# Weight loads, the w_down cast, B's divisions and merge loads placed otherwise in an eight-core hybrid encoder layer

**Trace summary.** One profiled execution on the slowest core, in us unless ns is written; L12 is line 12 of the kernel. 1 busy time (PEld: TensorE's weight loads), 2 busy tenths in 40 slices (PEclk: granted clock), 3 DMA queues, 4 the chain that ended last, 5 costly groups with the idle time before them and its releaser, 6 DMA issues.

```text
span 2561.3 us, 43591 instructions; the slowest of 8 cores (2539.9 to 2561.3 us)
## 1 busy us (share of the span) xinstructions
PE 2464.6 (96%) x14006; PEld 1180.0 (46%) x14268; DVE 1314.9 (51%) x2102; ACT 1099.1 (43%) x1936; POOL 406.1 (16%) x452
## 2 busy tenths in 40 slices
PE   6998899999999999999998999999999999999999
PEld 3553344444444445554554444444444444444444
DVE  4775568887555446555665888741322213122231
ACT  5785677777676764465553111130211202021120
POOL 2221000000000012233333766600000000000000
PEclk9999999999999999999999999999999999999999
DMA  7779765554344577658687999892020211202010
GB/s 168 171 184 159 152 137 127 124 124 121 99 117 108 161 219 200 171 192 233 196 260 239 295 320 318 272 304 84 20 74 25 58 42 42 83 9 74 25 41 34
DMA packets 257904, 370.28 MB, mean 145 GB/s; under 512 B 70868, under 2 KB 197076, under 8 KB 252276
## 3 DMA queue, kind: packets, MB, share of 16 engines
q1 hardware_dynamic: 222884, 294.57, 37.5%
q0 software_dynamic: 34800, 72.89, 15.4%
HBM read 274.53 MB, written 148.96 MB: 165 GB/s over the span
## 4 chain that ended last, share of the span: by engine, by line
PE 87%; DMA 6%; issue 2%; ACT 2%; DVE 1%; SPq 0%; POOL 0%; DVEq 0%; ACTq 0%; POOLq 0%
PE p_b L1062 17%; PE p_b L1051 17%; PE p_b L978 15%; PE p_b L1014 11%; PE p_b L1011 6%; PE p_b L1026 6%; PE p_b L852 4%; PE p_b L1038 4%; PE p_b L805 3%; PE p_b L992 2%; DMA sGT<-t_gob 2%; DMA sQB<-t_sst 1%; DMA t_wt<-w_mem_kv 1%; DMA t_wt<-w_in 1%; DMA t_xt<-x 1%
## 5 line engine op out<-in xcount | busy, mean ns | idle before, releaser
L978 PE MATMUL p_b<-t_hT,t_wt 128*128 128x512 bf16 x2063 | 497.9, 382 | 18.9 <-DVE t_sst L1248 10.8
L1062 PE MATMUL p_b<-t_wdn,t_upT 128*128 128x512 bf16 x2007 | 441.2, 379 | 2.2
L1051 PE MATMUL p_b<-t_h2Tt,t_wup 128*128 128x512 bf16 x2007 | 441.0, 379 | 2.2
L1182 ACT ACTIVATE t_rl<-p_b 128x512 f32<-128x512 f32 x256 | 152.8, 597 | 673.7 <-PE p_b L1051 672.0
L1014 PE MATMUL p_b<-t_hT,t_wt 128*128 128x512 bf16 x1480 | 353.8, 383 | 10.1 <-ACT t_tgb L1149 7.2
L978 PEld LDWEIGHTS p_b<-t_hT,t_wt 128*128 128x128 bf16 x2112 | 206.1, 98 | 261.4 <-issue 24.9
L1395 DVE TENSOR_TENSOR t_upT<-t_rl 128x512 bf16<-128x512 f32 x256 | 177.2, 693 | 269.1 <-ACT t_rl L1182 269.1
L1051 PEld LDWEIGHTS p_b<-t_h2Tt,t_wup 128*128 128x128 bf16 x2048 | 200.4, 98 | 241.6
L1062 PEld LDWEIGHTS p_b<-t_wdn,t_upT 128*128 128x128 bf16 x2048 | 200.4, 98 | 241.6
L1401 DVE TENSOR_TENSOR t_x<-p_b,t_x 128x512 f32<-128x512 f32 x64 | 44.3, 692 | 391.9 <-PE p_b L1062 391.9
L1149 ACT ACTIVATE t_tgb<-p_b,t_par 128x512 f32<-128x512 f32 x192 | 132.0, 688 | 199.4 <-PE p_b L1014 183.7
(11 more groups left out here) (106 smaller groups left out, 2635.0 us busy)
## 6 DMA issues: line engine op xcount, KB each, us to landing
sGT<-t_gob POOLq DMA_DIRECT2D x192, 128.0 KB, 3.9
t_gr<-sGT SPq DMA_DIRECT2D x64, 384.0 KB, 10.5
t_xt<-x SPq DMA_DIRECT2D x32, 512.0 KB, 5.9
t_xr<-x SPq DMA_DIRECT2D x32, 512.0 KB, 11.0
y<-t_xr SPq DMA_DIRECT2D x32, 512.0 KB, 10.7
t_x<-y SPq DMA_DIRECT2D x32, 512.0 KB, 4.7
y<-t_x SPq DMA_DIRECT2D x32, 512.0 KB, 2.9
t_wt<-w_in POOLq DMA_DIRECT2D x15, 1024.0 KB, 13.9
```

The source lines that it names most:

```text
L978: h = pe.matmul(bank[b][:, :], lhsT=w[:, kc, u.wcol:u.wcol + 128], rhs=src[:, kc, :], **st)
L1051: h = pe.matmul(bank[b][:, :], lhsT=wup[:, kc, c * 128:(c + 1) * 128], rhs=h2Tt[t % 2][:, kc, :], start=kc == 0, stop=kc == 7)
L1062: h = pe.matmul(bank[b][:, :], lhsT=upT[:, c, s * 128:(s + 1) * 128], rhs=wdn[:, c, half * 512:(half + 1) * 512], start=c == 0, stop=c == 31)
L1182: act.activation(out=rl[n % 2][:], in_=bank[n % 3][:, :], func=AF.Relu).then_inc(s_relu, 1)
```

**Starting point.**

| | us |
|---|---|
| measured times, three runs | 2560.83, 2922.16, 3009.87 (median 2922.16) |
| profiled execution, its own time | 2562.36 |
| its span on the slowest core | 2561.3 |
| TensorE matmul busy | 2464.6 (96%) |
| VectorE, ScalarE, GpSimd busy | 1314.9, 1099.1, 406.1 |
| first merge matmul of TensorE | 1380.78 |
| first up matmul of the MLP | 1673.55 |
| first down matmul of the MLP | 1728.8 |

**Reference program.**

```python
h = rms_norm(x, g_mix);  proj = h @ w_in        # (4096, 1024) @ (1024, 8960), float32
qa, ka, va, qb, kb, vb, qm, gate_logits = split(proj)
oa = banded_attention(rms_norm(qa), rms_norm(ka), va, ..., sink=sink_a)      # A
ob = dilated_attention(rms_norm(qb), rms_norm(kb), vb, ...)                  # B: three head groups, softmax-weighted
mk, mv = split(rms_norm(mem, g_mem) @ w_mem_kv)
om = memory_attention(rms_norm(qm), rms_norm(mk), mv)                        # M
y_br = einsum('nsbc,bcd->nsbd', stack([oa, ob, om]), w_branch)
x = x + sum_b(sigmoid(gate_logits + b_gate) * y_br) @ w_out
x = x + square(relu(rms_norm(x, g_mlp) @ w_up)) @ w_down                     # w_up (1024, 4096), w_down (4096, 1024)
```

**Patch.** Two buffers of their own (`wm`) are given to the memory weights, whose loads are issued at unit 42 and 58 of the projections, and one (`wkv`) to the first weights, with qb0's load at unit 26. The copy of w_down in DRAM is gone: the MLP's four loads of it read the float32 weights and cast them, issued by GpSimd and no longer by SyncE, at the same condition (all of w_out's matmuls done). The remaining late loads start later. B's division is issued as four operations of VectorE, between merge steps. Of the loads at the start of the merge, those of x's rows come between merge steps and no longer ahead of them. Two groups of semaphores become one.

```diff
-    w = {"kv": ("in", C_KA, 256, 0), "qa": ("in", C_QA, 512, 1), "kb0": ("in", C_KB, 512, 2),
-         "mk": ("mem", 0, 512, 0), "mv": ("mem", 512, 512, 1), "qb0": ("in", C_QB, 512, 2),
+    w = {"kv": ("in", C_KA, 256, 3), "qa": ("in", C_QA, 512, 1), "kb0": ("in", C_KB, 512, 2), "mk": ("mem", 0, 512, 4),
+         "mv": ("mem", 512, 512, 5), "qb0": ("in", C_QB, 512, 0), "qm": ("in", C_QM, 512, 1),
...
+        wt.append(place("wkv", [128, 8, 256], BF16, 202))
+        wt += ring("wm", 2, [128, 8, 512], BF16, 106, 8)
...
-        late_p = {25 + 7 * i: i for i in range(36)}
-        late_a = {8 + 18 * i: 36 + i for i in range(6)}
+        late_p = {116 + 12 * i: i for i in range(14)}
+        late_a = {8 + 10 * i: 14 + i for i in range(12)}
+        early_w = {26: "qb0", 42: "mk", 58: "mv"}
...
+            if ui in early_w:
+                put("wload", early_w[ui])
             if ui in late_p:
                 put("late", late_p[ui], "P", ui)
-            if 0 <= ui - mem_end - 4 < 70 and (ui - mem_end - 4) % 7 == 0:
-                put("aload", (ui - mem_end - 4) // 7)
+            if 0 <= ui - mem_end - 34 < 150 and (ui - mem_end - 34) % 15 == 0:
+                put("aload", (ui - mem_end - 34) // 15)
...
-        put("oload", 1)
         for m in (2, 3):
             put("grow", m)
-        put("gload")
-        for j in range(NXR):
-            put("xrow", j)
...
         for m in range(10):
             merge_step()
             if m == 0:
+                put("oload", 1)
                 put("rload", 1, 0)
+            if 1 <= m <= NXR:
+                put("xrow", m - 1)
+            if m == NXR + 1:
+                put("gload")
+            if m >= 6:
+                put("bout", 1, 0, m - 6)
             if m == 9:
-                put("bout", 1, 0)
                 put("bstore", 1, 0)
                 put("rload", 1, 1)
         for j in range(n_rows):
...
             merge_step()
+            if j in (1, 3, 5):
+                put("bout", 1, (j + 1) // 2, 0)
+                put("bout", 1, (j + 1) // 2, 1)
...
             if j in (1, 3, 5):
                 q4 = (j + 1) // 2
-                put("bout", 1, q4)
+                put("bout", 1, q4, 2)
+                put("bout", 1, q4, 3)
...
                 elif kind == "bout":
...
-                    dve.tensor_tensor(out=OTb[:], in0=Nacc[:, :, q4 * 512:(q4 + 1) * 512], in1=Rb[:],
+                    dve.tensor_tensor(out=OTb[:, hh, :], in0=Nacc[:, hh, q4 * 512:(q4 + 1) * 512], in1=Rb[:, hh, :],
                                       op=ALU.mult).then_inc(s_bout, 1)
...
                 elif kind == "late":
...
-                    else:
-                        r0 = 256 * (i - 26)
-                        pool.dma_start(out=WD[r0:r0 + 256, :], in_=w_dn_d[r0:r0 + 256, :]).then_inc(s_late[2], 16)
...
+                elif kind == "dnload":
+                    i, = key
+                    q.wait_ge(s_wa, 64)
+                    pool.dma_start(out=wdn[:, 8 * i:8 * (i + 1), :],
+                                   in_=w_dn_d[1024 * i:1024 * (i + 1), :].rearrange("(c p) n -> p c n", p=128)
+                                   ).then_inc(s_wdn[i], 16)
...
-                elif kind == "dnload":
-                    i, = key
-                    q.wait_ge(s_late[2], 256)
-                    q.wait_ge(s_wa, 64)
-                    sp.dma_start(out=wdn[:, 8 * i:8 * (i + 1), :],
-                                 in_=WD[1024 * i:1024 * (i + 1), :].rearrange("(c p) n -> p c n", p=128)
-                                 ).then_inc(s_wdn[i], 16)
```

More of the change, by code:

```diff
@@ L102, in weight_tables @@
 def weight_tables():
-    w = {"kv": ("in", C_KA, 256, 0), "qa": ("in", C_QA, 512, 1), "kb0": ("in", C_KB, 512, 2),
-         "mk": ("mem", 0, 512, 0), "mv": ("mem", 512, 512, 1), "qb0": ("in", C_QB, 512, 2),
-         "qm": ("in", C_QM, 512, 0), "kb1": ("in", C_KB + 512, 512, 1), "qb1": ("in", C_QB + 512, 512, 2),
-         "kb2": ("in", C_KB + 1024, 512, 0), "qb2": ("in", C_QB + 1024, 512, 1), "vb2": ("in", C_VB + 1024, 512, 2),
-         "vb1": ("in", C_VB + 512, 512, 0), "vb0": ("in", C_VB, 512, 1)}
+    w = {"kv": ("in", C_KA, 256, 3), "qa": ("in", C_QA, 512, 1), "kb0": ("in", C_KB, 512, 2), "mk": ("mem", 0, 512, 4),
+         "mv": ("mem", 512, 512, 5), "qb0": ("in", C_QB, 512, 0), "qm": ("in", C_QM, 512, 1),
+         "kb1": ("in", C_KB + 512, 512, 2), "qb1": ("in", C_QB + 512, 512, 0), "kb2": ("in", C_KB + 1024, 512, 1),
+         "qb2": ("in", C_QB + 1024, 512, 2), "vb2": ("in", C_VB + 1024, 512, 0), "vb1": ("in", C_VB + 512, 512, 1),
+         "vb0": ("in", C_VB, 512, 2)}
     for i in range(6):
@@ L118, in weight_tables @@
         newest[slot] = name
+    nth["mk"] = nth["mv"] = 2
     return w, following, before, nth
@@ L262, in build_program @@
     WOUT = dt_s("sWOUT", [D, D])
-    WD = dt_s("sWD", [4096, D])
     with ExitStack() as es:
@@ L541, in build_program @@
                 tile_t(0, 0, p0, 0, False)
-            b_steps[-1]["post"] += [("bln", 0, q4), ("rstore", 0, q4), ("rload", 0, q4), None, None, None, None, None, ("bout", 0, q4),
-                                    ("bstore", 0, q4)]
+            b_steps[-1]["post"] += [("bln", 0, q4), ("rstore", 0, q4), ("rload", 0, q4), None, None, None, None, None, ("bout", 0, q4, 0),
+                                    ("bout", 0, q4, 1), ("bout", 0, q4, 2), ("bout", 0, q4, 3), ("bstore", 0, q4)]
         for p0 in range(2048, 4096, 256):
@@ L707, in build_program @@
         s_xt = sems("s_xt", NX)
-        s_w = sems("s_w", 3)
+        s_w = sems("s_w", 5)
+        s_w.append(s_w[4])
         s_wh = sems("s_wh", 2)
@@ L715, in build_program @@
         s_stg = sems("s_stg", 2)
-        s_late = sems("s_late", 3)
+        s_late = sems("s_late", 2)
         s_kar, s_watab = sem("s_kar"), sem("s_watab")
@@ L740, in build_program @@
         s_hl = sems("s_hl", 2)
-        s_x4, s_yst = sems("s_x4", 4), sems("s_yst", 4)
+        s_x4 = sems("s_x4", 4)
         s_up, s_relu, s_upt, s_dn, s_fin = (sem("s_" + n) for n in ("up", "relu", "upt", "dn", "fin"))
@@ L1352, in vector_program @@
                 elif kind == "bout":
-                    S2, q4 = key
+                    S2, q4, hh = key
                     t = 4 * S2 + q4
@@ L1398, in vector_program @@
                     x = x4[:, s, half * 512:(half + 1) * 512]
-                    q.wait_ge(s_x4[s], 16 * (t + 1))
+                    q.wait_ge(s_x4[s], 16 * (2 * t + 1))
                     q.wait_ge(s_dn, no[item])
@@ L1436, in gpsimd_program @@
                         pool.dma_start(out=WBR[r0:r0 + 256, :], in_=w_br_d[r0:r0 + 256, :]).then_inc(s_late[1], 16)
-                    elif i < 26:
+                    else:
                         r0 = 256 * (i - 22)
                         pool.dma_start(out=WOUT[r0:r0 + 256, :], in_=w_out_d[r0:r0 + 256, :]).then_inc(s_late[1], 16)
-                    else:
-                        r0 = 256 * (i - 26)
-                        pool.dma_start(out=WD[r0:r0 + 256, :], in_=w_dn_d[r0:r0 + 256, :]).then_inc(s_late[2], 16)
                 elif kind == "xn" and key[0] >= 1:
@@ L1637, in sync_program @@
                         q.wait_ge(s_score, n_am)
-                    q.wait_ge(s_bout, n - 1)
+                    q.wait_ge(s_bout, 4 * (n - 1))
                     q.wait_ge(s_rst, 16 * min(n, 5))
@@ L1642, in sync_program @@
                     S2, q4 = key
-                    q.wait_ge(s_bout, no[item])
+                    q.wait_ge(s_bout, 4 * no[item])
                     sp.dma_start(out=OT[4 * S2 + q4, :, 4:8, :], in_=OTb[:]).then_inc(s_ob, 16)
@@ L1714, in sync_program @@
                     ring_landed(q, s_y3, j + 1)
-                    q.wait_ge(s_yst[s], 16 * t)
+                    q.wait_ge(s_x4[s], 16 * 2 * t)
                     sp.dma_start(out=x4[:, s, :], in_=y_d[128 * j:128 * (j + 1), :]).then_inc(s_x4[s], 16)
@@ L1720, in sync_program @@
                     q.wait_ge(s_fin, 8 * t + 2 * s + 2)
-                    sp.dma_start(out=y_d[128 * j:128 * (j + 1), :], in_=x4[:, s, :]).then_inc(s_yst[s], 16)
-            ring_landed(q, s_yst, n_rows)
+                    sp.dma_start(out=y_d[128 * j:128 * (j + 1), :], in_=x4[:, s, :]).then_inc(s_x4[s], 16)
+            ring_landed(q, s_x4, 2 * n_rows)
             ring_landed(q, s_y3, n_rows)
```

**Estimate beforehand.** The prediction took TensorE to bound the kernel, its matmuls filling 2464.6 of 2561.3 us. Gains of 21 us from idle time and a loss of 17 us waiting for w_down gave 2562 - 21 + 17 = 2558 us, range 2535 to 2585.

**Effect.** Run time stayed within half a per cent, up by 0.41%.

The changed kernel takes 2568.99 us (median of seven runs, 2567.09 to 2570.15). The kernel before, run beside it, took 2557.07 to 2560.83 us. The ratio is 1.0041, with a 95% interval of 1.0026 to 1.0055: 0.4% slower, a small but real loss.

A forecast was written before the change was run, and what follows sets the result against it.

The forecast's parts named there:

- No change to speak of: Whole kernel: 2558 us against 2562, with a chance of 0.87 of staying within 2%.
- TensorE bounds the kernel, and only its 96.7 us of idle time can move.: Whole kernel: matmuls take 2464.6 of 2561.3 us and none is removed, so only 96.7 us of idle time can change.
- The memory weights' own buffers end a wait of 4.4 us.: Memory weights: buffers of their own were to end TensorE's wait of 4.4 us for them.
- Fewer late loads give 6 us.: Early projections: fewer late loads end some 6 of 10.8 us in which Q and K stores hold up VectorE and TensorE.
- 2 for the clock: TensorE's clock, which fell with the waits to be ended: an estimated gain of 2 us more.
- x's rows behind the gate rows give 8 us at the merge's start.: Merge start: x's rows no longer ahead of the gate rows, ending about 8 of 9.8 us of waiting.
- Shorter divisions give 1 us.: B's divisions on VectorE: issued as shorter operations, an estimated gain of about 1 us.
- The casting loads need 50 us of the DMA engines, not 26, and TensorE waits 13 to 17 us.: MLP's w_down loads: about 50 us for 8 MB against 26 in bfloat16; TensorE waits 13 us, 17 with contention and clock.
- the other traffic of the stretch: Between up and down matmuls' starts: w_up's second half, x rows and stores take about 23 us of DMA time.
- one sum with one deadline: Same MLP stretch: 73 us of loads together, against about 60 until the last quarter of w_down is wanted.
- The prediction's way to the other side: MLP: casting loads at two thirds rate, small early gains, wait 50 to 60 us, about 2615 us; slower by over 2%: 0.08.

**Why the prediction was half right, and wrong in its sign.**

The forecast was 2558 us, a sum of -21 and +17 on 2562; the measured time is 2569, with a ratio of 1.0041 (1.0026 to 1.0055). "No change to speak of" held, the sign did not. **The main cause of the outcome: a gain of 22.9 us in the projections, because no late weight load runs in their first part, is eaten by 22.0 us in the MLP's first tile, where w_down's casting loads, issued on a queue of their own, keep w_up and w_down from landing in time; 7.1 us in the merge, from B's division in four pieces between the merge steps, then tip it to slower.** These are stretches of the slowest core; on the others the first is 14.2 to 25.2 us. With w_down's bfloat16 copy and SyncE's loads of it put back, and nothing else, the kernel took 2548.12 us. With the division in one operation too it would take about 2541 us, an estimate from these two figures; no run has both.

The sign failed by three terms of the sum: 8 us forecast as a gain at the merge's start were 0.3, 1 us forecast as a gain from the divisions was a loss of 7.1, and 17 us forecast as a loss in the MLP were 22.0. That is about 21 us to the bad; the early gain, 22.9 us where about 12 were forecast, makes good only half of it.

The steps, one by one:

- *TensorE bounds the kernel, and only its 96.7 us of idle time can move.* It held, but for the clock: at the lower level a matmul takes longer, so that the up and down matmuls' busy time rose by 7.0 us (882.2 to 889.2) beside their 15.0 us of waits.
- *The memory weights' own buffers end a wait of 4.4 us.* The wait is gone, but the buffers aren't needed for it. With the three old buffers and the late loads starting later it is gone too, and A begins at 592.8 to 599.4 us as with the new buffers. With the new buffers and the late loads started early it is gone as well, but A begins as late as before. So either part ends this wait, and only the late loads' start brings the time.
- *Fewer late loads give 6 us.* The cause was right, the size far too small: the whole gain up to attention A is 22.9 us, where the prediction had 4.4 + 6 and part of 2 for the clock. With the late loads back at one per seventh unit from unit 25 on, A begins at 611.7 to 618.2 us again, and the kernel takes 2587 us or more. It is their being early that costs and not their number: all 42, started at unit 116, leave A's start at 594 to 602 us. The prediction read one wait row; but the waits are many and small, on several engines, and the clock falls with them. From 120 to 260 us the DMA share was 0.89 in the kernel before, 0.80 with early loads put back and 0.57 in the changed kernel; TensorE was busy for 127.9, 128.0 and 135.5 us, at a clock of 0.97, 0.96 and 1.00.
- *x's rows behind the gate rows give 8 us at the merge's start.* This did not come: from the first merge to the first w_out matmul it takes 35.8 us, before 36.1. The longest wait for products there is 6.7 us, before 5.9, and its chain now reads

```profile
1366.51 2.25 DMA sRD<-t_Dacc
...
1368.82 0.32 SPq L1655
...
1369.23 11.56 DMA t_gr<-sGT
```

  and in the kernel before

```profile
1388.85 9.68 DMA sRD<-t_Dacc
...
1398.58 0.33 SPq L1640
...
1399.01 7.43 DMA t_gr<-sGT
```

  The gate row stands in SyncE's queue behind the store of B's divisors (sRD) and the load that reads them back. With x's rows gone from ahead of it the store lands in 2.3 us and no longer in 9.7, so that part of the prediction was right. But the gate row, issued 10.8 us after the merge's first matmul, then takes 11.6 us and no longer 7.4: o's 1.5 MB, the divisors' 1 MB, four rows of x with 2 MB and further gate rows are under way with it. It lands 3.3 us earlier than before, counted from the first merge matmul, and the rest of the way to the first w_out matmul takes 2.9 us longer. What the prediction had wrong: x's rows went out of the gate rows' way in the queue, but not off the DMA engines, and the queue still stands for 9.6 us until ScalarE has made the divisors, with the gate rows behind them. No run tried less volume there, or gate rows ahead of the divisors, so which of the two binds stays open.
- *Shorter divisions give 1 us.* **This is the step that failed in sign**: the division costs 7.1 us. In one operation of 2048 elements it took VectorE 2.8 us; in four pieces between the merge's products 6.0 us, in a stretch in which VectorE is busy for about 53 of 60 us. TensorE's waits for the products grew by 3.7 us, and its matmuls took 3.3 us longer, as the clock fell behind waits of 2.04 us. With one operation put back, the stretch from the first w_out to the first up matmul fell from 263.8 to 256.6 us; with the four pieces kept, but one behind the other, to 257.7 us. A piece takes 0.68 us alone; in the merge, beside GpSimd's additions (mostly 1.27 to 1.53 us each), it takes 1.07 to 1.75 us. The Trainium skill, page "SBUF — State Buffer", section "SBUF: two separate sides", says that a VectorE operation with two SBUF inputs and a GpSimd operation that reads SBUF take a shared pair of ports in turns, each for its whole instruction. The traces agree: the pieces, with both inputs in SBUF, are the slow ones, while a product that started at 1430.31 us, which reads one input from PSUM, kept its 0.69 us beside a GpSimd addition that started at 1430.28. That the place of the pieces costs about 6 of the 7 us by this sharing alone is not shown: a pair of pieces also stands ahead of the next products in VectorE's list, and no run parts the two.
- *The casting loads need 50 us of the DMA engines, not 26, and TensorE waits 13 to 17 us.* The estimate of 50 us was good: 53 us measured, and 27 us for the bfloat16 read (the 26 was luck: it was read from the landing time of one quarter). The cost was 22.0 us and not 17: 15.0 us of waits and 7.0 us of clock. **The term that was too small is the other traffic of the stretch**, put at 23 us: it took 38.7% of 80 us, or 31 us, so that the sum is 84 us and not 73. (The two queues' shares sum to 1.05, so packets overlap a little and the 31 may be somewhat high; in the kernel before it was 60 less 27, or 33 us.) And more of the wait fell where the prediction did not look, on w_up (9.6 us) and not on w_down (5.4 us); over the eight cores 8.4 to 9.8 and 4.6 to 10.4. It treated the stretch as one sum with one deadline, the last quarter of w_down. But w_up's second half is wanted 28 us after the tile begins, and it now shares the engines with four loads that GpSimd issues all at once, the first of them 2.3 us ahead of it. With a bfloat16 copy and the same issuer, w_up is late by 9.6 us all the same on the slowest core. w_up's landing went from 15.3 us to 37.5 us beside those bfloat16 loads. The Trainium skill, page "DMA: Bandwidth & Descriptors", section "Queues, rings and completion order", says that each DMA engine takes packets from its queues in turns; by that the loads of GpSimd's queue get their share whatever is more urgent. The landing times of 37.5 us against 15.3 agree.

The prediction's way to the other side, casting loads at two thirds of the rate, did not happen. The kernel became slower without it. That the total still came within 11 us of the forecast is luck: the early gain, nearly twice as large as forecast, hid half of what the merge and the MLP cost beyond it.

**What to carry to other kernels.**

Background loads are cheap only where the DMA engines have room: judge them by the DMA share of the stretch (here shares of 0.80 and 0.89 cost TensorE time, 0.57 and 0.68 did not) and by the sum of all small waits in it, not by the one wait that names a load. A load that casts while reading costs about twice the DMA time of one from a narrow copy (53 against 27 us for 8 MB here), so a copy made in a quiet stretch can pay though it moves more bytes; and a load on a second queue takes its share from the urgent ones on the first, so its deadline and theirs have to be checked one by one. Taking a load out of a queue's way does not take it off the DMA engines. Cutting a VectorE operation into pieces is not free where GpSimd works on the same memory: look at what GpSimd does at the very moment at which each piece would run, and at how long TensorE then waits, as the three waits of 2 us here cost about half as much again in clock.

**What the runs showed of the hardware that was not expected.**

- A VectorE multiplication of 128x512 float32 elements from two SBUF tensors took 0.68 us at the median in the first half of attention B, and 1.44 us at the median, up to 1.75 us, in the merge, beside GpSimd's additions. The slowest of the first half, 1.64 us, started 0.2 us after a multiplication of GpSimd. One of 128x2048 took 2.28 us there and up to 2.83 us in the merge. So the loss goes by meetings and not by elements: at most 0.55 us for one operation, 1.4 us for four pieces at a stretch and 3.3 us for four in two pairs.
- A casting DMA from float32 to bfloat16 kept the 16 engines busy for 53 us for 8.39 MB written, a plain one of the same size 27 us. The bytes read doubled with the cast, and so did the packets of that queue (4160 against 2112); no run parts the two.
- TensorE's granted clock fell to 0.66 on average over the 15 us with the wait of 7.1 us, and to 0.91 and 0.90 over 20 us each with waits of 2.5 and 5.4 us, which is some time at 1.2 instead of 2.4 GHz. That added almost half as much again as the waits themselves (7.0 us on 15.0 us). In the merge it fell after two of three waits of 2.04 us, and not after waits of up to 1.1 us.
